# Splitting the value products of a cross attention into three passes over high and low parts

**Profile.** The page is one execution under the profiler, slowest core; times in us unless marked ns, Lnnn a source line. Parts: engine busy times, 40 slices in busy tenths (PEclk is TensorE's granted clock), DMA queues, the critical chain, the costliest instruction groups (busy, mean ns, idle before and its releaser), DMA issues.

```text
span 1758.2 us, 22344 instructions
## 1 busy us (share of the span) xinstructions
PE 1708.2 (97%) x8268; PEld 1389.3 (79%) x8268; DVE 981.4 (56%) x1296; ACT 677.9 (39%) x948; POOL 150.7 (9%) x154
## 2 busy tenths in 40 slices
PE   8999999989999999998999999999999999999999
PEld 6888888867787788886888888876777777788887
DVE  4333338886964674457333333447967769744442
ACT  4222222234345464534322222235454545732221
POOL 0000001020004611012000000003011020000000
PEclk9999999999999999999999999999999999999999
DMA  5332237633221344222332323332232322143331
GB/s 207 97 95 95 95 132 241 199 111 115 73 73 57 124 142 145 61 72 96 104 99 96 95 95 108 97 95 66 83 97 79 95 81 84 60 132 108 107 100 70
DMA packets 50467, 183.83 MB, mean 105 GB/s; under 512 B 5664, under 2 KB 5920, under 8 KB 50016
## 3 DMA queue, kind: packets, MB, share of 16 engines
q1 hardware_dynamic: 44352, 161.50, 28.6%
q10 hardware_dynamic: 5040, 16.00, 2.7%
q0 software_dynamic: 1008, 5.41, 0.9%
HBM read 180.79 MB, written 2.10 MB: 104 GB/s over the span
## 4 chain that ended last, share of the span: by engine, by line
PE 88%; DVE 8%; ACT 2%; issue 2%; DMA 0%; DVEq 0%; ACTq 0%
PE proj L365 80%; DVE w_lo L357 2%; DVE h L621 1%; ACT w_hi L350 1%; DVE y L1611 1%; PE aux L1456 1%; PE aux L1443 1%; PE aux L1248 1%; PE proj L1269 1%; DVE h L567 1%; PE aux L1433 1%; DVE a_lo L627 0%; DVE score L885 0%; PE aux L1436 0%; DVE md L911 0%
## 5 line engine op out<-in xcount | busy, mean ns | idle before, releaser
L357 DVE TENSOR_TENSOR w_lo<-raw,w_hi 128x1024 fp32r<-128x1024 f32 x304 | 384.6, 1266 | 429.6 <-ACT w_hi L350 422.8
L365 PE MATMUL proj<-a_hi,w_hi 128*128 128x512 f32 x1504 | 597.7, 397 | 24.8 <-DVE a_lo L627 9.3
L365 PE MATMUL proj<-a_hi,w_lo 128*128 128x512 f32 x1504 | 588.7, 391 | 0.0
L365 PE MATMUL proj<-a_lo,w_hi 128*128 128x512 f32 x1504 | 588.3, 391 | 0.0
L350 ACT ACTIVATE w_hi<-raw 128x1024 fp32r<-128x1024 f32 x304 | 319.7, 1053 | 235.0 <-PE proj L365 211.6
L365 PEld LDWEIGHTS proj<-a_hi,w_hi 128*128 128x128 f32 x1504 | 284.4, 189 | 92.6 <-issue 21.0
L365 PEld LDWEIGHTS proj<-a_lo,w_hi 128*128 128x128 f32 x1504 | 284.3, 189 | 60.6 <-issue 2.9
L365 PEld LDWEIGHTS proj<-a_hi,w_lo 128*128 128x128 f32 x1504 | 284.0, 189 | 60.1
L365 PE MATMUL proj<-hid_hi,w_hi 128*128 128x512 f32 x352 | 137.8, 391 | 0.0
L365 PE MATMUL proj<-hid_hi,w_lo 128*128 128x512 f32 x352 | 137.0, 389 | 0.0
L365 PE MATMUL proj<-hid_lo,w_hi 128*128 128x512 f32 x352 | 136.9, 389 | 0.0
(11 more groups left out here) (320 smaller groups left out, 1952.5 us busy)
## 6 DMA issues: line engine op xcount, KB each, us to landing
raw<-stream SPq DMA_DIRECT2D x304, 512.0 KB, 3.5
ctxk<-ada_in ACTq DMA_DIRECT2D x12, 512.0 KB, 3.6
ctxv<-ada_in ACTq DMA_DIRECT2D x12, 512.0 KB, 3.8
h<-x_in SPq DMA_DIRECT2D x4, 512.0 KB, 6.6
out<-h ACTq DMA_DIRECT2D x8, 256.0 KB, 2.0
btab<-rpb_in POOLq DMA_DIRECT2D x4, 384.0 KB, 3.6
cond_row<-cond_in ACTq DMA_DIRECT2D x1, 1024.0 KB, 7.1
side<-mem_in POOLq DMA_DIRECT2D x1, 1024.0 KB, 5.2
```

What stands on the lines that cost most here:

```text
L357: nc.vector.tensor_tensor(w_lo[:, st.slot], raw[:, st.slot], w_hi[:, st.slot].bitcast(F32), ALU.subtract).then_inc(lo_ready, 1)
L365: mm = nc.tensor.matmul(dst, a, b, start=start and n == 0, stop=stop and n == 2)
```

**Old kernel.**

| what | value |
|---|---|
| median of 3 runs | 1759.61 us (1759.53 to 1759.68) |
| the profiled execution | 1759.86 us, its span 1758.2 us |
| PE busy | 1708.2 us, 97% of the span |
| DVE busy | 981.4 us, 56% |
| ACT busy | 677.9 us, 39% |
| chain that ended last | PE 88%, DVE 8%, ACT 2% |

**Computes.**

```python
def _memory_cross_attention(h, mem, mem_g, mem_b, wq, wk, wv, wo):
    m = _layer_norm(mem, mem_g, mem_b)
    q = (h @ wq).reshape(B, T, X_HEADS, X_HEAD_DIM)      # T = 512, 4 heads of 256
    k = (m @ wk).reshape(B, M, X_HEADS, X_HEAD_DIM)      # M = 256
    v = (m @ wv).reshape(B, M, X_HEADS, X_HEAD_DIM)
    s = jnp.einsum('bthd,bmhd->bhtm', ...) * (X_HEAD_DIM ** -0.5)
    p = jax.nn.softmax(s, axis=-1).astype(h.dtype)
    o = jnp.einsum('bhtm,bmhd->bthd', p, v).reshape(B, T, D_MODEL)
    return o @ wo
```

**Modification.** The values of the memory are kept as `memv_hi` (written by ACT as `memv` was) and `memv_lo`, which DVE makes with four new subtractions (`dve_memv_lo`), two behind the LN2 chunk n = 6 and two behind the first query strip's split. Now DVE, not ACT, frees the PSUM buffers of the values. The turned weights are kept as `xpt_hi` (by ACT) and `xpt_lo`, made by DVE with one new subtraction for each unit (`turned_lo`); PE's values, and its turn two units later, wait for that one (`a_pl`) in place of ACT's copy (`a_pt`). The 32 fp32 products become 96 fp32r passes of 128x256.

```diff
                     for t in range(MB):
                         g = Nth(G_MEMV + MB * half + t)
-                        nc.scalar.activation(memv[:, t, half * W5:(half + 1) * W5], result(act, st, g),
-                                             ACT.Copy).then_inc(proj_read[g.slot], 1)
+                        nc.scalar.activation(memv_hi[:, t, half * W5:(half + 1) * W5], result(act, st, g),
+                                             ACT.Copy).then_inc(mv_hi, 1)
+
+        def dve_memv_lo(dve, half):
+            for t in range(MB):
+                g = Nth(G_MEMV + MB * half + t)
+                cols_of = slice(half * W5, (half + 1) * W5)
+                dve.wait_ge(mv_hi, MB * half + t + 1)
+                nc.vector.tensor_tensor(memv_lo[:, t, cols_of], proj[:, g.slot], memv_hi[:, t, cols_of].bitcast(F32),
+                                        ALU.subtract).then_inc(proj_read[g.slot], 1)
...
             def turn(u):
                 pe.wait_ge(a_norm, 2 * u + 2)
                 if u >= 2:
-                    pe.wait_ge(a_pt, u - 1)
+                    pe.wait_ge(a_pl, u - 1)
...
             def values(u):
-                pe.wait_ge(a_pt, u + 1)
+                pe.wait_ge(a_pl, u + 1)
...
-                        mm = nc.tensor.matmul(proj[:, g.slot, dk * M:(dk + 1) * M], memv[:, mt, at:at + P],
-                                              xpt[:, u % 2, mt], start=(mt == 0), stop=(mt == MB - 1))
+                        mm = product(proj[:, g.slot, dk * M:(dk + 1) * M], memv_hi[:, mt, at:at + P],
+                                     memv_lo[:, mt, at:at + P], xpt_hi[:, u % 2, mt], xpt_lo[:, u % 2, mt],
+                                     mt == 0, mt == MB - 1)
...
+            def turned_lo(u):
+                dve.wait_ge(a_pt, u + 1)
+                nc.vector.tensor_tensor(xpt_lo[:, u % 2].rearrange("p m t -> p (m t)"), aux[:, 2 + u % 2],
+                                        xpt_hi[:, u % 2].rearrange("p m t -> p (m t)").bitcast(F32),
+                                        ALU.subtract).then_inc(a_pl, 1)
...
                 if u >= 2:
                     norm(u)
+                if u:
+                    turned_lo(u - 1)
                 if u >= 2:
                     take(u - 2)
+            turned_lo(UNITS - 1)
             take(UNITS - 2)
             take(UNITS - 1)
...
             for n in range(KD):
                 dve_normalise(dve, LN2, n, n + 1 + n // (KD - 1))
                 dve_only_splits(dve, S_MEMK, 6 + n, 7 + n)
+                if n == 6:
+                    dve_memv_lo(dve, 0)
...
             for n in range(KD):
                 split_lo(dve, Nth(S_XQ + n + 3))
+                if n == 0:
+                    dve_memv_lo(dve, 1)
```

More of the change, by code:

```diff
@@ L228, in hybrid_blocks @@
             memk = sb("memk", [P, KD, M], F32, ph)
-            memv = sb("memv", [P, MB, D], F32, ph)
+            memv_hi = sb("memv_hi", [P, MB, D], F32R, ph)
+            memv_lo = sb("memv_lo", [P, MB, D], F32R, ph)
             xp = sb("xp", [P, 2, 2, M], F32, ph)
-            xpt = sb("xpt", [P, 2, MB, M], F32, ph)
+            xpt_hi = sb("xpt_hi", [P, 2, MB, M], F32R, ph)
+            xpt_lo = sb("xpt_lo", [P, 2, MB, M], F32R, ph)
             xs = sb("xs", [P, 3, 8, 2], F32, ph)
@@ L312, in hybrid_blocks @@
             sem(n) for n in ("a_sc", "a_max", "a_exp", "a_norm", "a_tr", "a_pt", "a_pv", "a_hi_s"))
+        a_pl, mv_hi = sem("a_pl"), sem("mv_hi")
         ck_sq, ck_ms, ck_std, ck_ready = sem("ck_sq"), sem("ck_ms"), sem("ck_std"), sem("ck_ready")
@@ L1335, in turned @@
                     act.wait_ge(a_pv, u - 1)
-                nc.scalar.activation(xpt[:, u % 2].rearrange("p m t -> p (m t)"), aux[:, 2 + u % 2],
+                nc.scalar.activation(xpt_hi[:, u % 2].rearrange("p m t -> p (m t)"), aux[:, 2 + u % 2],
                                      ACT.Copy).then_inc(a_pt, 1)
```

**Outcome.** About level: a run takes 0.20% more time than it did.

| | before | after |
|---|---|---|
| median of 12 runs | 1759.41 us (1755.95 to 1760.19) | 1762.66 us (1760.96 to 1764.11) |
| ratio, 95% interval | | 1.0020 (1.0012 to 1.0027) |
| profiled execution, its span | 1759.86 us, 1758.2 us | 1763.01 us, 1761.4 us |
| PE busy, DVE busy | 1708.2 us, 981.4 us | 1708.7 us, 988.5 us |

The changed kernel is 3.25 us slower by the medians, 3.2 us by the spans. Predicted were 1761.6 us and a range up to 1763.4. The direction and the two places were right; the size was 2.0 us where 3.2 were measured. In the profiled execution a third term makes the difference: PE's clock. How much of it is in the median is not shown.

What follows compares the result with a forecast made beforehand. PE was taken to bound the kernel (88% of the chain), with waits for DVE ahead of strip 16 and in the attention. 0 + 0.76 + 1.22 = +1.98 us on 1759.61 gave 1761.6 us, range 1759.4 to 1763.4.

Steps and rivals of the forecast that it cites:

- the two places: Where the added cost was placed: ahead of strip 16, +1.22 us, and at the end of the attention, +0.76 us.
- PE's saving gains nothing in the loop: Attention loop: values shortened by 0.29 us only make PE wait longer for DVE; gain 0, period still 3.89 us.
- The wait of the turn's weight load: Sign in the attention loop: PE's wait for DVE's scaling at each turn grows from 0.18 to about 0.5 us.
- the loop it is held against: Attention: a second loop of 3.89 us through turn, scores, DVE's maximum and scaling, without the values.
- turned_lo in the loop is covered: Attention loop: the subtraction's 0.61 us fits in DVE's 1.87 us wait for ACT's `a_hi`; cost 0 up to u = 5.
- The end of the attention, +0.76 us: values(7) waits for turned_lo(7) behind take(5), so the fp32 sums start 0.76 us later; bounds +0.4 and +1.2.
- The memory values, +1.22 us: Two subtractions ahead of `h` of chunk 7 on DVE delay strip 16 by 1.22 us; bounds 0 and 1.38.
- From there the chain is PE's for 22.05 us on end, and again to the scores, so nothing takes it back: From strip 16 on: PE bounds the chain, so the delay of 1.22 us ahead of it stays in full.
- the rival with a chance of 0.08: PE's clock falls behind the wait ahead of strip 16, grown to 1.98 us; 1.6 us more, 1763.2 us; chance 0.08.
- The sum, +1.98 us: Whole kernel: 0 for the loop, 0.76 for the attention's end and 1.22 for the memory values, giving 1761.6 us.
- the outcome called the forecast: Whole kernel: both terms arrive with sizes within their bounds, 1760.8 to 1762.6 us; chance 0.66.
- slower by over 0.2%: Whole kernel above 1763.1 us: the clock rival, the subtraction on the loop's path and half of the rest; chance 0.13.

Runs made afterwards that it cites:

- e5_two_passes: The changed kernel without the passes of memv_hi with xpt_lo, 64 value passes in place of 96; ratio 1.0014 to the kernel before.
- e6_four_passes: The changed kernel with a fourth pass, memv_lo with xpt_lo, added to each value product, 128 passes; ratio 1.0022 to the kernel before.
- e2_tail_moved: The changed kernel with turned_lo of the last unit ahead of take(5) instead of behind it; ratio 1.0009 to the kernel before.
- e1_front_moved: The changed kernel with the first two memory-value subtractions moved, one ahead of strip 15's split, one behind strip 16's; ratio 1.0003 to the kernel before.
- e3_front_alone: The kernel before with the four memory-value subtractions alone, their result never read, values still fp32; ratio 1.0010 to the kernel before.
- The two filled kernels: e4_filled and e12_longer_filled, with unused PE passes put into the wait ahead of strip 16; ratios 1.0012 and 1.0018 to the kernel before.
- e8_reordered: The changed kernel with both moves of e7_both_moved and another order in DVE's and ACT's attention loops, norm(u + 1) replacing norm(u); ratio 0.9980 to the kernel before.
- e7_both_moved: The changed kernel with the edits of e1_front_moved and e2_tail_moved together; ratio 0.9994 to the kernel before.
- e9_before_reordered: The kernel before, with fp32 values, and the order of e8_reordered in DVE's and ACT's attention loops; ratio 0.9993 to the kernel before.
- e4_filled: The changed kernel with eight unused passes of 512 columns on PE ahead of strip 16; ratio 1.0012 to the kernel before.
- e10_longer_wait: The changed kernel with two more subtractions of the same size at the place of the first two; ratio 1.0018 to the kernel before.
- e12_longer_filled: The kernel of e10_longer_wait with 13 unused passes of 512 columns on PE behind the last memory strip; ratio 1.0018 to the kernel before.
- the new order: The order of DVE's and ACT's attention loops in e8_reordered, and alone on the kernel before in e9_before_reordered; ratios 0.9980 and 0.9993.

**Why the prediction was right or wrong, step by step.**

- *PE's saving gains nothing in the loop*: right. The distance was 3.89 us before and after, and e5_two_passes and e6_four_passes show the corner from both sides. The passes are 0.12 us apart. The wait of the turn's weight load was to grow to about 0.5 us; it shows 0.28 to 0.29, where it was 0.18, so this sign missed. The rest is in the distances: the turn starts 0.36 us behind the last pass (729.04 - 728.68), 0.24 more than a pass's 0.12, and the scores 0.49 us behind the turn in place of 0.43. Of the loop it is held against, the prediction named the scores as the step ahead of DVE's maximum; the chain names the take, which ends at the same time. The gain of nothing is the same by either.
- *turned_lo in the loop is covered*: right. take still waits 1.27 us for ACT's `a_hi`, where it waited 1.87 us: the cover is down by the 0.61 us of the subtraction and not used up.
- *The end of the attention, +0.76 us*: measured 0.73 from last turn to sums, 0.74 in the whole stretch; e2_tail_moved takes it away.
- *The memory values, +1.22 us*: measured 1.19 in the wait; e1_front_moved takes it away, e3_front_alone makes it alone.
- *"From there the chain is PE's for 22.05 us on end, and again to the scores, so nothing takes it back"*: this step failed. Nothing gave the delay back, but PE didn't keep its 22.05 us either. The clock was the rival with a chance of 0.08 and a price of 1.6 us; it came in four of five profiles with this wait, at 1.63 us. The price was right. The chance was wrong, and the prediction's own trace could have told. It called the stretch ahead of 816.19 "full strips" and the one ahead of 467.61 one "in which PE did little". In the six us ahead of these records PE was busy for 3.29 us and 3.97 us: the other way round. And the rows end at 820; behind the next wait of the same kind, 2.12 us ahead of 821.90, the clock did fall. So of the three waits of about two us there, two were followed by a fall. Windows of the trace before:

```profile
810.20:816.20 6.00, 3.29 (x15) 2.05 (x13) 5.53 (x9) 3.37 (x5) 0.70 (x1) 1.00 0.38 103
821.90:825.90 4.00, 4.00 (x11) 3.13 (x12) 4.00 (x5) 2.38 (x3) 3.33 (x3) 0.57 0.23 92
```

  Why the clock falls behind one such wait and not behind another stays open. What PE did ahead doesn't tell them apart: ahead of strip 16 it was busy for 3.44 of six us in the profile after, with a fall, and for 3.42 in e3_front_alone, without one:

```profile
656.09:662.09 6.00, 3.42 (x14) 2.18 (x12) 5.87 (x9) 3.14 (x4) 1.78 (x2) 1.00 0.32 107
```

  The first of the two waits of the stretch at 816.19 is 2.11 to 2.13 us long in all 14 profiles, and the clock is below 1.00 in the next four us in 7 of them.
- *The sum, +1.98 us*: the two terms came to 1.19 + 0.74 = 1.93 us. The missing third is the clock's 1.63 us; the spans differ by less than the three together because of the 0.31 us given below the table.
- *The range and the chances*: the time lies inside the range because room for one fall was left in it; the outcome called the forecast, 1760.8 to 1762.6 us, was missed by a little. Two sums don't come out: the bounds given for the terms (0.4 to 1.2 and 0 to 1.38 us) make 1760.0 to 1762.2 us, and the parts named for "slower by over 0.2%" add up to 0.08 + 0.06 + 0.02 = 0.16, not 0.13.

The Trainium skill (TensorE: Matmul & The Clock Gate, "Part 1: The HAM clock gate") says that the throttled state is the default one and activity is what releases it. The two filled kernels agree: unused work kept the clock at 1.00.

What stays open: how often the clock falls in runs without a profile. The changed kernel's twelve runs lie in two groups, five at 1760.96 to 1761.68 us and seven at 1762.31 to 1764.11, as a fall in some would make them. But the kernel before has such groups too: of the 30 runs beside those of e5_two_passes to e8_reordered, 11 lie at 1755.54 to 1756.63 us and 19 at 1758.34 to 1760.09, and the profiles of e7_both_moved, e8_reordered and e9_before_reordered, without the fall at 467 us, belong to the lower group of their runs. So groups some 2 us apart can come from that place alone. The runs of e4_filled make no groups. Those of e10_longer_wait make two, eight at 1760.37 to 1761.32 us and four at 1763.39 to 1765.21; the profiled one, with the fall, is in the upper, and their median of 1760.88 us is below the 1762.25 of e12_longer_filled (each on another chip). The profiled run of e6_four_passes, with a fall too, is the fastest of its eleven. The runs can't settle it.

**What to carry to other kernels.**

An operation that is free on average is dear at the one place where the bounding engine already waits for the queue it is put into; look there for the next idle slot of that queue, or put it behind the instruction that is waited for. If a loop's period is set by another engine's order, a faster product gains little until that order is changed: in the traces here 0.35 us with the old order and 1.93 us with the new (the new order alone gave 1.11). And where a wait of PE grows from below one us to about two, look up every wait of that length in the trace and what the clock did behind it, past the first rows: here two of three had a fall behind them, so the clock's price belonged among the likely outcomes and not the remote ones.

**What the runs showed of the hardware.**

- One fp32 product of 128x256 takes 0.43 us of PE and its three fp32r passes 0.36.
- A fall behind 1.95 to 1.97 us of idle cost 1.60 to 1.64 us (46.67 to 46.71, less 45.07), and behind 3.15 us 2.86 (47.93 - 45.07): it stayed down for longer.
- The same instructions have the clock up or down from one execution to the next. In the kernel before at 466 to 471 us, behind 2.03 us of idle, and in e7_both_moved, with the same instructions up to there, behind 0.42 us:

```profile
466.00:471.00 5.00, 3.39 (x8) 2.77 (x9) 4.93 (x5) 3.87 (x6) 0.00 (x0) 0.66 0.30 104
```
```profile
466.91 0.47 PE L368 MATMUL proj<-w_hi,a_hi 128*128 128x512 f32 x1 [0.42 <-ACT mv L1021]
...
466.00:471.00 5.00, 4.58 (x36) 3.78 (x33) 4.97 (x5) 3.18 (x6) 0.00 (x0) 1.00 0.33 108
```

  Strip 16 starts at 660.42 us in the one and at 658.22 in the other. Such differences can be part of why the runs of one kernel spread over 4 us, and they are why distances within a trace were needed here.
